# VectorE turns the rows of U between the two groups of one-hot rows, one cycle later

## The diff under test

In the spreading, VectorE's turn stands behind the second group of a cycle before. After the change, it stands ahead of the odd group, so between the two groups of the next cycle; in the first cycle (`b` of 0 and 1) there is none. The loop holds 31 turns instead of 32, and the last of them goes to the loop behind it, where it comes first. The lists of the other engines, all waits and all buffers stay as they are.

```diff
         self.chosen_vector()
         for b in range(S // self.NB):
-            self.spread_vector(b)
-            if b % 2:
+            if b % 2 and b > 1:
                 self.turn_vector(e)
                 e += 1
+            self.spread_vector(b)
         while e < NKEYS:
             self.turn_vector(e)
             e += 1
```

## The program it belongs to

```python
q = (t @ w_query).reshape(n_tok, P_HEADS, 2, P_DQ)
sc = jnp.einsum('thcd,hckd->thck', q, sub_keys)
s1, i1 = lax.top_k(sc[:, :, 0], P_TOPK)
s2, i2 = lax.top_k(sc[:, :, 1], P_TOPK)
...
experts = (e1 * P_NKEYS + e2)        # 8 heads x 16 experts for each token
gates = jax.nn.softmax(top_s)
...
act = jax.nn.gelu(jnp.einsum('td,tkd->tk', tb, expert_u[eb]), approximate=False) * gb
return jnp.einsum('tk,tkd->td', act, expert_v[eb])
```

## Where the time went without the edit

| what | before |
|---|---|
| time, median of 3 runs (lowest to highest) | 8341.07 us (8340.95 to 8342.83) |
| the profiled execution: its time / its span | 8345.86 us / 8344.1 us |
| TensorE matmul busy, share of the span | 6593.9 us, 79% |
| VectorE busy, share of the span | 2392.4 us, 29% |
| spreading, 6395 to 6932 us: first one-hot rows to the last cycle's product | 537 us |
| in 6393 to 6932 us: VectorE's turns waited for the products | 292.9 us, 31 times |
| in 6393 to 6932 us: TensorE's spread matmuls waited for one-hot rows | 143.9 us, 32 times |
| TensorE busy in 6600 to 6700 us / in 7200 to 7400 us | 74.93 of 100 us / 200.00 of 200 us |

### Its profile

One profiled execution on the slowest core, in us unless ns is written; L12 is line 12 of the kernel. 1 busy time (PEld: TensorE's weight loads), 2 busy tenths in 40 slices (PEclk: granted clock), 3 DMA queues, 4 the chain that ended last, 5 costly groups with the idle time before them and its releaser, 6 DMA issues. The chain is left out here.

```text
span 8344.1 us, 63294 instructions
## 1 busy us (share of the span) xinstructions
PE 6593.9 (79%) x24968; PEld 3953.6 (47%) x24968; DVE 2392.4 (29%) x5358; ACT 1286.9 (15%) x2441; POOL 299.1 (4%) x351
## 2 busy tenths in 40 slices
PE   6866677686757776989857777777887779999998
PEld 3333566333346642544445555556344444444443
DVE  0152111104311111000055555555177442110001
ACT  0041011003201110000033333332011221000000
POOL 0000000000000000000011111111000000000000
PEclk9878899897878888999877777777899899999999
DMA  6102877221157735122110000000252335534442
GB/s 211 64 18 69 294 281 264 73 96 39 63 192 276 277 130 193 67 98 86 53 22 18 18 18 18 18 18 13 102 124 61 110 112 152 127 100 158 145 161 103
DMA packets 606070, 926.15 MB, mean 111 GB/s; under 512 B 55632, under 2 KB 425296, under 8 KB 591312
## 3 DMA queue, kind: packets, MB, share of 16 engines
q1 hardware_dynamic: 560192, 884.36, 32.3%
q10 hardware_dynamic: 40976, 20.97, 0.9%
q0 software_dynamic: 4608, 16.78, 0.5%
HBM read 728.03 MB, written 193.99 MB: 110 GB/s over the span
## 5 line engine op out<-in xcount | busy, mean ns | idle before, releaser
L2567 PE MATMUL PS<-HT,UT 128*128 128x512 f32 x2048 | 886.9, 593 | 0.0
L2601 PE MATMUL PS<-W,room 128*128 128x512 f32 x2048 | 879.1, 593 | 0.0
L291 PE MATMUL PS<-HT,W 128*128 128x512 f32 x1792 | 792.1, 603 | 94.6 <-PEq L107 94.6
L2601 PEld LDWEIGHTS PS<-W,room 128*128 128x128 f32 x2048 | 390.1, 190 | 488.8 <-issue 488.6
L2567 PEld LDWEIGHTS PS<-HT,UT 128*128 128x128 f32 x2048 | 387.1, 191 | 469.7 <-issue 469.4
L1062 PE MATMUL PS<-XT,W 128*128 128x128 f32 x5120 | 596.5, 278 | 7.8 <-ACT YB L1108 7.8
L1062 PEld LDWEIGHTS PS<-XT,W 128*128 128x128 f32 x5120 | 584.6, 194 | 22.8 <-issue 15.8
L291 PEld LDWEIGHTS PS<-HT,W 128*128 128x128 f32 x1792 | 347.0, 194 | 521.0 <-issue 519.5
L313 DVE COPY stage<-PS 128x512 f32<-128x512 f32 (+1 forms) x102 | 63.6, 623 | 1381.0 <-PE PS L291 948.0
L288 PE MATMUL PS<-W,HT 128*128 128x512 f32 x896 | 393.1, 602 | 34.3 <-PEq L107 34.3
L2700 DVE STREAM_TRANSPOSE UT<-W 128x1024 f32<-128x1024 f32 x128 | 158.8, 1242 | 688.8 <-PE PS L2567 667.7
(11 more groups left out here) (453 smaller groups left out, 8352.7 us busy)
## 6 DMA issues: line engine op xcount, KB each, us to landing
W<-in_w_in SPq DMA_DIRECT2D x42, 2048.0 KB, 8.6
W<-in_w_exp_gate SPq DMA_DIRECT2D x80, 1024.0 KB, 6.4
W<-in_w_exp_up SPq DMA_DIRECT2D x80, 1024.0 KB, 9.2
WD<-in_w_exp_down SPq DMA_DIRECT2D x80, 1024.0 KB, 11.0
W<-in_expert_u SPq DMA_DIRECT2D x512, 128.0 KB, 6.0
W<-in_expert_v SPq DMA_DIRECT2D x32, 2048.0 KB, 7.5
XB<-XS SPq DMA_DIRECT2D x80, 512.0 KB, 10.0
YS<-YB SPq DMA_DIRECT2D x80, 512.0 KB, 9.7
```

The source lines that it names most:

```text
L291: t = pe.matmul(ps, c.W[n][:, d, m * P:(m + 1) * P], h[:, d, 0:width], start=(d == 0), stop=(d == ND - 1))
L2567: t = pe.matmul(c.PS[e % 2][:], self.UT[e % self.AHEAD][:, d, :], c.HT[:, d, :], start=(d == 0), stop=(d == ND - 1))
L2601: t = pe.matmul(c.PS[2 * tt + col][:], self.GE[n % 3][:, q, tt * P:(tt + 1) * P], self.V[n % 2][:, q, col * BANK:(col + 1) * BANK], start= ...
```

## Timing with the edit

Change in run time: -1.1%.

| what | before | after |
|---|---|---|
| time, median (lowest to highest) of 4 runs each | 8341.01 us (8335.84 to 8342.83) | 8244.61 us (8241.98 to 8256.06) |
| ratio after to before, 95% interval | | 0.9888 (0.9871 to 0.9905) |
| the profiled execution: its time / its span | 8345.86 / 8344.1 us | 8245.35 / 8243.6 us |
| first one-hot rows begin | 6395.14 us | 6385.27 us |
| first turn of the spreading to its last, 31 cycles | 528.31 us | 437.67 us |

The kernel is 1.1% faster. The spans differ by 100.5 us: 90.6 us in the 31 cycles and 9.9 us ahead of them, where the two programs are the same. From the last turn of the spreading (its "last" is turn 59) to the end, both take the same time.

What follows compares the result with a forecast made beforehand. The prediction took a ring between VectorE and TensorE to bound the spreading: 1.17 + 3.32 + 2.35 + 7.03 = 13.9 us per cycle instead of 17.0. Saving 3.15 us in 31 cycles gave 8341 - 98 = 8243 us, range 8237 to 8260.

Steps and rivals of the forecast that it cites:

- The ring and the group that leaves it: Spreading, VectorE and TensorE: the even group's 3.15 us leave each of 31 cycles, 17.0 to 13.9 us; 98 us in all.
- The odd group's matmuls: TensorE in the spreading: 2.35 us per cycle; if as slow as the even group's, 15 us lost over 31 cycles.
- Loads of U, just in time or late by a microsecond or two: Loads every fourth cycle of the spreading: might delay the turn needing them, at most 15 us in all.
- All of the gain should reach the program's end: Behind the spreading TensorE has no gaps, so all 98 us should reach the end: 8243 us.
- The strongest way to the other side: Spreading: gate stores and U loads crowd, eight loads each delay the ring 15 us; 120 us back, 8363 us; slower 0.01.

## Looking back

### Why the prediction was right

The main cause of the outcome is that the even group of one-hot rows, 3.15 us of VectorE's work, left the chain from one product to the next and runs beside the product. With the new order kept and the even group alone held until the product's end, the kernel took 8346.56 us, 1.0001 of the time before: the whole gain was gone.

The prediction went by a ring of turn, two groups, their matmuls and the product, each step released by the one before it and the turn by the last product: 17.0 us, from which one group goes: 3.15 us in each of 31 cycles, 98 us, and 8243 us. Measured were 8244.61 us. In the profiled execution a cycle fell from 17.04 to 14.12 us, by 2.92, and the 31 cycles together by 90.6 us. The times' ratio, 0.9871 to 0.9905, stands for 79 to 108 us and holds both 98 and 90.6. That the median came within 2 us of the forecast is partly luck: the two profiled spans differ by another 9.9 us ahead of the spreading, where the programs are the same, and in six profiled executions of this study that stretch ended anywhere from 6385.3 to 6395.1 us.

The terms, one by one:

- **The ring and the group that leaves it: right.** With filler products on TensorE, whose results nothing uses and which held its clock at 1.00 in both orders, the 31 cycles took 515.13 us in the old order and 416.37 us in the new: 98.8 us, or 3.19 us in each cycle, where the forecast had 3.15. A further test of the ring was to put the turn behind the odd group too: turn and odd group then left the ring, cycles took 10.44 us and the kernel 8138.47 us.
- **The odd group's matmuls: mis-sized.** The prediction took 2.35 us for them, as before, and priced the slow case at 2.81 us for 2.33, 15 us over all cycles. Both were figures of a mixed clock. Before, TensorE waited 4.5 us in each cycle with its clock at 1.00, and the clock then fell to 0.50 during the even group's matmuls; it came back to 1.00 within the odd group's. After, it waits 2.7 us, and the odd group's matmuls took 1.86 us in 21 cycles (full clock) and 3.23 to 3.49 us in ten (half clock for all or most of them, with the product's first part slow as well in four of the ten). The 21 cycles came to 13.44 us in the mean where the forecast's sum is 13.9: 0.45 us over 31 cycles is 14 us more gain. The ten long cycles took back 21.1 us. Together that is the 7 us between 97.7 and 90.6.
- **The clock behind it: shown.** With two filler products in that wait the granted clock stayed at 1.00, and all 31 cycles took 13.4 to 13.5 us, 21.3 us less in the trace. In the old order, four fillers in each cycle brought 13.2 us in the trace and 8329.51 us for 8347.33. So the clock is the smaller part of this story, in both directions. The Trainium skill ("TensorE: Matmul & The Clock Gate", section "What's actually happening") says that the throttled clock is the default and that activity releases it; the traces agree on the second part, with 0.95 in the mean over the cycles without the fillers and 1.00 with them.
- **Loads of U, just in time or late by a microsecond or two: they held nothing up.** In the changed kernel's profile the traffic that began with a load issued at 6604.49 was over by about 6623, and the turn that needed it came at 6623.37, released by the product. The forecast "just in time" was right: this load's last part landed 0.4 us ahead of its turn, and no turn of these cycles waited for a load.
- **All of the gain should reach the program's end: right.** From the spreading's last turn on, both kernels took 1405.04 us.
- **The strongest way to the other side**, stores and loads that crowd together until each load of U holds the ring up by 15 us, did not occur at cycles of 14 us. At cycles of 10.44 us loads were late for seven turns, and even that cost TensorE nothing.

### What to carry to other kernels

When two engines wait for each other in turn, write down the ring from one release to the next, and look for work on it that doesn't need the last release: here one group of one-hot rows stood behind a wait only because of its place in VectorE's program order. Moving one call took that group off the ring, and moving it one group further took everything off but the engine that has to be busy. And take a matmul's price from rows with the granted clock beside them: the same sixteen instructions cost 1.86, 2.33, 2.81 or 3.49 us here, by where the clock changed.

### What the runs showed of the hardware

- TensorE's clock fell, or did not, behind waits of the same length. In the changed kernel TensorE waited some 2.7 us for the odd group in all 31 cycles; in ten of them the clock was at 0.50 in the matmuls that followed, in 21 it was not. What made the difference the runs don't show. Behind the waits of 4.5 us before, the clock fell in every cycle read; with fillers, with waits of at most 1.1 us left, it stayed at 1.00.
- Where the clock came back differed too: in six of the ten long cycles it was back at 1.00 by the product's first instructions, and the product took 7.03 us; in the other four it stayed at 0.50 into the product, which took 8.28 to 8.35 us.
- The product's 16 instructions took 7.03 us in the rows read of all these kernels wherever the clock was at 1.00. The product of the changed kernel at 6602.81 us is one of them, and beside it the memory traffic was at 437 GB/s, as this window shows; it left no trace in TensorE's time.

```profile
6606.00:6609.00 3.00, 3.00 (x8) 1.33 (x8) 0.00 (x0) 0.00 (x0) 0.00 (x0) 1.00 1.11 437
```
